# Stick-breaking scores of two heads in one step, alternating over the row halves

**Trace summary.** The page is one execution under the profiler, slowest core; times in us unless marked ns, Lnnn a source line. Parts: engine busy times, 40 slices in busy tenths (PEclk is TensorE's granted clock), DMA queues, the critical chain, the costliest instruction groups (busy, mean ns, idle before and its releaser), DMA issues. The chain is left out here.

```text
span 541.1 us, 7452 instructions; the slowest of 8 cores (527.1 to 541.1 us)
## 1 busy us (share of the span) xinstructions
PE 492.0 (91%) x2816; PEld 371.7 (69%) x2816; DVE 233.6 (43%) x535; ACT 199.9 (37%) x389; POOL 178.2 (33%) x221
## 2 busy tenths in 40 slices
PE   7999979999789999998899999879989888199995
PEld 6778758888668877887688888678677664033341
DVE  1257644534325439898563624250475370300001
ACT  3645232423425236446375631354605440100010
POOL 3767911646221315538133454343310300000000
PEclk9999979999969999999999999998999999589999
DMA  8958815022220123030228459977555999979993
GB/s 213 312 131 221 191 39 137 11 106 79 78 78 2 26 54 78 2 78 3 76 79 193 97 160 314 320 228 201 198 201 139 243 345 343 347 255 297 325 351 141
DMA packets 38518, 90.50 MB, mean 167 GB/s; under 512 B 9121, under 2 KB 19910, under 8 KB 33236
## 3 DMA queue, kind: packets, MB, share of 16 engines
q1 hardware_dynamic: 37972, 89.18, 55.3%
q0 software_dynamic: 224, 0.79, 0.5%
q10 hardware_dynamic: 288, 0.07, 0.1%
HBM read 87.63 MB, written 4.49 MB: 170 GB/s over the span
## 5 line engine op out<-in xcount | busy, mean ns | idle before, releaser
L1269 PE MATMUL psum<-WR,XT 128*128 128x512 f32 (+2 forms) x1140 | 272.1, 386 | 2.9 <-POOL WR L2559 2.9
L1269 PEld LDWEIGHTS psum<-WR,XT 128*128 128x128 f32 x1140 | 201.6, 192 | 35.7 <-POOL WR L2559 3.9
L2559 POOL TENSOR_TENSOR WR<-RAW,WR 128x256 fp32r<-128x256 f32 (+2 forms) x192 | 145.1, 784 | 189.1 <-ACT WR L1821 189.0
L1821 ACT ACTIVATE WR<-RAW 128x512 fp32r<-128x512 f32 (+2 forms) x96 | 54.2, 588 | 61.0 <-DMA RAW<-in_w_in_dram 36.9
L2592 POOL TENSOR_TENSOR own_st<-own_st,st 128x1 f32<-128x1 f32 (+1 forms) x5 | 2.9, 580 | 131.3 <-DVE own_st L2138 103.2
L1757 PE MATMUL psum<-own_weights,X 128*64 128x512 f32 (+1 forms) x192 | 41.4, 588 | 0.0
L1915 ACT ACTIVATE prob<-prob,st 128x256 f32<-128x256 f32 (+3 forms) x48 | 23.3, 525 | 34.6 <-DVE st L2290 28.9
L2592 POOL TENSOR_TENSOR st<-st 128x8 f32<-128x8 f32 (+1 forms) x14 | 23.0, 1640 | 26.3 <-DVE st L2206 24.3
L1757 PEld LDWEIGHTS psum<-own_weights,X 128*64 128x64 f32 x192 | 14.0, 143 | 24.9 <-issue 24.5
L1485 PEld LDWEIGHTS psum<-ones_up,probT 128*128 128x128 f32 x216 | 29.1, 196 | 2.6 <-DVE probT L957 0.4
L1485 PE MATMUL psum<-ones_up,probT 128*128 128x128 f32 x216 | 29.8, 280 | 0.0
(11 more groups left out here) (277 smaller groups left out, 626.8 us busy)
## 6 DMA issues: line engine op xcount, KB each, us to landing
own_weights<-in_own_weights_dram SPq DMA_DIRECT2D x41, 1024.0 KB, 17.9
RAW<-in_w_in_dram SPq DMA_DIRECT2D x7, 1024.0 KB, 5.0
RAW<-in_w_in_dram SPq DMA_DIRECT2D x13, 512.0 KB, 5.9
own_weights<-in_own_weights_dram SPq DMA_DIRECT2D x8, 768.0 KB, 14.3
RAW<-in_w_out_dram SPq DMA_DIRECT2D x4, 1024.0 KB, 6.4
RAW<-in_w_in_dram SPq DMA_DIRECT2D x4, 768.0 KB, 10.3
x_T_raw<-in_x_T_dram SPq DMA_DIRECT2D x8, 256.0 KB, 9.7
R<-in_x_dram SPq DMA_DIRECT2D x4, 512.0 KB, 14.5
```

The lines of the kernel that those rows point to most:

```text
L1269: last = pe.matmul(outp, stationary(x), moving(y), start=start and n == 0, stop=stop and n == 2)
L1821: act.activation(WR[:, s % RING, 0, 0:w], RAW[:, g % 2, q, 0:w], ACT.Copy).then_inc(w_hi, 1)
L2559: last = pool.tensor_tensor(WR[:, s % RING, 1, lo:hi], RAW[:, g % 2, q, lo:hi], WR[:, s % RING, 0, lo:hi].bitcast(F32), ALU.subtract)
```

**Timings so far.**

| | before |
|---|---|
| time, median of 3 | 540.47 us (539.62 to 541.83) |
| the profiled execution: its own time | 543.66 us |
| its span on the slowest core (core 6) | 541.1 us |
| TensorE matmul busy | 492.0 us, 91% |
| VectorE busy | 233.6 us, 43% |
| ScalarE busy | 199.9 us, 37% |
| GpSimd busy | 178.2 us, 33% |

**Task.**

```python
def stick_breaking_attention(q, k, v):
    ...
        z = jnp.einsum('bhqd,bhkd->bhqk', q_i, k).astype(jnp.float32) * ATTN_SCALE
        strict = pos[None, :] < t[:, None]
        log_keep = jnp.where(strict, jax.nn.log_sigmoid(-z), 0.0)
        suffix = lax.cumsum(log_keep, axis=3, reverse=True) - log_keep
        a = jnp.where(strict, jnp.exp(jax.nn.log_sigmoid(z) + suffix), 0.0)
        return jnp.einsum('bhqk,bhkd->bhqd', a.astype(v.dtype), v)
```

**Patch.** A step ZZ stands for the scores of heads h and h+1, h even. It waits for what either head's Z waited for, except the Z of its own first head, and ZZ steps of a pair follow each other by at least three quarters. On TensorE the matmuls of the two heads alternate, each into its own score bank; VectorE's two copies stay as they were, one after the other. The plan's numbers for sp, sp_b, F and OS are not changed.

```diff
 LAGS = {
-    ... ("Z", "qt"): 8, ("sp_b", "sp"): 1,
+    ... ("Z", "qt"): 8, ("Z", "Z"): 3, ("sp_b", "sp"): 1,
     ("Z", "F"): 2, ("gates1", "ev"): 1,
 }
+    if kind == "ZZ":
+        h, g = at
+        return [other for e in range(2) for other in follows(("Z", h + e, g)) if other[:2] != ("Z", h)]
...
         for g in range(3):
-            on(a + z_pace * g, ("Z", h, g))
+            if h % 2 == 0:
+                on(a + z_pace * g, ("ZZ", h, g))
             on(a + f + f_pace * g, ("F", h, g))
...
-                    for one in ([("S", step[1], step[2] + e, step[3]) for e in range(2)] if step[0] == "SS" else [step]):
+                    pairs_ = {"SS": lambda: [("S", step[1], step[2] + e, step[3]) for e in range(2)],
+                              "ZZ": lambda: [("Z", step[1] + e, step[2]) for e in range(2)]}
+                    for one in pairs_.get(step[0], lambda: [step])():
...
                     _, h, g = step
-                    wait_sc(step)
+                    if h % 2:
+                        continue
+                    wait_sc(("Z", h + 1, g))
...
-                    bank = SC[nth[step] % 2]
+                    banks = [SC[nth["Z", h + e, g] % 2] for e in range(2)]
+                    last = [None, None]
                     for j in KEYS[g]:
                         col = KEY_COLS[j] - GROUP_AT[g]
                         w = SEQ - P * j
-                        product(bank[:, col:col + w], lambda x: part_of(K1, "sb", h, x)[:, P * j:P * j + P],
-                                lambda y: part_of(Q1, "sb", h, y)[:, P * j:SEQ], True, True)
+                        for r, (x, y) in enumerate(((0, 0), (0, 1), (1, 0))):
+                            for e in range(2):
+                                last[e] = pe.matmul(banks[e][:, col:col + w], part_of(K1, "sb", h + e, x)[:, P * j:P * j + P],
+                                                    part_of(Q1, "sb", h + e, y)[:, P * j:SEQ], start=r == 0, stop=r == 2)
                         for part in range(2):
-                            last = half_mask(bank[:, col:col + P], 1, h % 2, part)
-                    last.then_inc(sc_in, 1)
+                            for e in range(2):
+                                last[e] = half_mask(banks[e][:, col:col + P], 1, e, part)
+                    for e in range(2):
+                        last[e].then_inc(sc_in, 1)
```

More of the change, by code:

```diff
@@ L195 @@
 LAGS = {
-    ("S", "qt"): 3, ("T", "S"): 2, ("O", "T"): 3, ("F", "sp_b"): 3, ("OS", "F"): 2, ("xt", "gx"): 1, ("Z", "qt"): 8, ("sp_b", "sp"): 1,
+    ("S", "qt"): 3, ("T", "S"): 2, ("O", "T"): 3, ("F", "sp_b"): 3, ("OS", "F"): 2, ("xt", "gx"): 1, ("Z", "qt"): 8, ("Z", "Z"): 3, ("sp_b", "sp"): 1,
     ("Z", "F"): 2, ("gates1", "ev"): 1,
@@ L300 @@
 ]
-RANK = {"gates1": -6, "logf": -4, "qb": -3, "C": -3, "qa": -2, "O": 0, "T": 1, "OS": 1.5, "F": 2, "sp_b": 2.5, "SS": 3, "Z": 3, "sp": 4, "gx": 4.2,
+RANK = {"gates1": -6, "logf": -4, "qb": -3, "C": -3, "qa": -2, "O": 0, "T": 1, "OS": 1.5, "F": 2, "sp_b": 2.5, "SS": 3, "ZZ": 3, "sp": 4, "gx": 4.2,
         "xt": 4.4, "qt": 4.5}
@@ L377, in ready @@
                     return False
-                pair = ("S" if step[0] == "SS" else step[0], other[0])
+                pair = ({"SS": "S", "ZZ": "Z"}.get(step[0], step[0]), other[0])
                 if pair in LAGS and q < given[other] + LAGS[pair]:
```

**Outcome.** Run time went up by 1.7%.

The changed kernel takes 550.12 us (median of 4 runs, 547.33 to 551.3) against 540.11 us before: 1.0172 times, 95% interval 1.0127 to 1.0218. The forecast was 542.7 us, at most 545.5.

A forecast was written before the change was run, and what follows sets the result against it. TensorE was taken to bound the kernel where the change acts: waits of 9.2 us, less 6.0 saved, less about 1 of small waits absorbed, make 2.2 us more, passed on whole: 542.7 us, between 539.5 and 545.5.

The forecast's parts named there:

- TensorE sets the pace: Stick-breaking steps between input projection quarters: TensorE is the bound, little of that stretch idle, each quarter 0.76 us.
- the end moves with this stage: What follows starts when this stage ends, so its 2.2 us more were passed on whole to the end.
- pairing saves 6.0 us of TensorE time: Score steps: two heads on alternate row halves cost no more than one, so four heads in two pairs save 6.0 us.
- the forecast's 3.0: A head's three score steps with their masks: about 3.0 us, from 1.02 us for the first and 1,280 columns against 512.
- the third score step of a pair comes too late for its chain: Before heads 0's and 2's first suffix products: chain near 11 us against 6.1 and 5.5 us work; waits 4.7 and 4.5.
- the new waits absorb about 1 us of small waits: On TensorE, the two new waits take in about 1 us of small waits, which is subtracted from the loss.
- a wait costs its own length: TensorE's two new waits, before heads 0's and 2's first suffix products, were counted as 9.2 us of loss.
- The strongest way to the other side: Scheduled gaps, stretched by other TensorE work, hide both waits; 6.0 us arrive at the end: 534.5 us.

**Why the kernel became slower, and where the prediction went wrong.**

The change makes TensorE, which sets the pace, wait twice for the chain behind the stick-breaking scores, 5.28 and 4.53 us, and each wait halves its granted clock for the work that follows, which costs another 4.3 us; the pairing saves only 6.0. The sum, 9.8 + 4.3 - 6.0 = 8.1 us, is the 8.6 us by which the stage from the first stick-breaking score step to the last suffix product grew, but for 0.5 us. Most of the rest belongs to the clock: the 4.3 us are read from a kernel with both waits filled by matmuls of no use, which has a further wait of 0.41 us, of the first head's output product for ScalarE, that the changed kernel does not have.

- **That TensorE sets the pace here, and that the end moves with this stage: right.** The stage, from the first stick-breaking score step to the last suffix product, grew from 72.64 to 81.27 us on the median core, the kernel by 1.0172 times 540.1 us, 9.3 us (6.9 to 11.8).
- **That pairing saves 6.0 us of TensorE time: right.** Two heads' steps of 512 columns take 1.02 us, as one head's did, and a pair's three steps 3.00 us (the 1.02 scaled by the columns alone, 1,280 against 512, is 2.55; the forecast's 3.0 rested on what it allowed for the masks). With only heads 2 and 3 paired, the stretch that lost head 2's scores shrank by 3.07 us. I read this saving as the alternation's, and that was half the truth: with the two heads put one after the other in the same step, not alternating, a pair takes 4.46 us, against 3.00 alternating and 5.98 singly. The Trainium skill, "TensorEngine Tiling (Array Packing)", Key Properties, says that different tiles of the array can load weights and multiply in parallel; the trace agrees, with six matmuls of 64 rows in 0.97 us where three took 0.96.
- **That the third score step of a pair comes too late for its chain, and TensorE waits about 4.7 and 4.5 us: right, a little short, and the second figure by luck.** It waited 5.28 and 4.53 us. By the prediction's own terms, a chain of near 11 us less 6.1 and 5.5 us of work, the waits would have been 4.9 and 5.5. Ahead of the first one the eight quarters took 5.7 us and not 6.1, with 10.9 us from the copies to the product; ahead of the second the work took 5.7 us, but the chain only 10.1, for VectorE's last two instructions ran 0.8 us shorter there. With heads 0 and 1 alone paired only the first wait was there and the kernel took 1.0055 times the time before (1.0026 to 1.0085); with heads 2 and 3 alone only the second, and 1.0085 times (1.0048 to 1.0122). With heads 0 and 1 alone, moving the third step forward cut the first from 5.28 to 2.59 us.
- **That the new waits absorb about 1 us of small waits that stood there before: wrong.** Those of 0.7, 0.6 and 0.8 us are all still there behind the new ones, at about the same length.
- **That a wait costs its own length: wrong, and this is the step that failed.** The forecast added up waits of 9.2 us less the 6.0 saved, less about 1 us, and has no term for the clock. Behind the first wait the clock stood at 0.50, two matmuls of 512 columns took 1.19 us instead of 0.62, and nine of the projection 3.59 us instead of about 2.3. With matmuls of no use put into both waits, as long as before, the clock stayed at 1.00 and that stage came back from 81.27 to 76.95 us; the kernel then took 1.0088 times the time before (1.0049 to 1.0128) instead of 1.0172. The Trainium skill, "TensorE: Matmul & The Clock Gate", What's actually happening, calls the throttled clock the default that activity releases, with two levels, 1.2 and 2.4 GHz; the trace agrees, with 1.00 ahead of the wait and 0.50 behind it.

With the measured terms in their places the forecast of 2.2 us more gains 0.6 for the waits, 1 for what was not absorbed and 4.3 for the clock, and becomes 8.1 us, or 548.2 us, inside the interval of the result and outside the range I gave. The strongest way to the other side, that other work stretches the gaps until they hide the waits, did not come about: the eight quarters ahead of the first wait took 5.7 us, with nothing between them.

**What to carry to other kernels.**

When two items are done in one step on the engine that sets the pace, the second item moves ahead of the first item's last part, so look at the first consumer: count the work that lies between that last part and the consumer, against the latency of the chain on the other engines. A new wait of TensorE is to be priced with the slow clock behind it: here 9.8 us of waits cost 14.1 or more. Matmuls of no use put into a wait show in one run how much of a loss is the wait and how much the clock.

**What the runs showed of the hardware that was not expected.**

Short waits of TensorE lowered the clock, and not on every core. With heads 0 and 1 alone paired and their third step moved forward, a wait of 2.59 us lowered it on seven of eight cores in one execution (with 1.38 us of waiting some 12 us earlier). On the eighth, with the same wait, it stayed up: there the two matmuls behind it took 0.70 us, against 0.90 to 1.19 elsewhere. Timeline of TensorE on that core, 7; on core 1 the nine matmuls of the last line took 4.05 us:

```profile
213.09 0.70 PE L1546 MATMUL psum<-soft_parts,suffix_sb 128*128 128x512 f32 x2 [2.59 <-DVE soft_parts L2381]
213.63 0.92 PE L1546 MATMUL psum<-soft_parts,tri_sb 128*128 128x384 f32 x6
214.39 2.29 PE L1280 MATMUL psum<-WR,XT 128*128 128x512 f32 x9
```

So the same wait costs a different amount from core to core: the stage from the first score step to the last suffix product was 73.37 us there and 76.21 on core 1. With the wait of 2.59 us filled as well, one core of eight had its clock fall already behind the wait of 1.38 us: the granted clock had a mean of 0.55 over 2 us there, and six matmuls took 2.72 us instead of 1.63. And after the same waits the slow clock does not last equally long: in the changed kernel the stretch from the first suffix product of head 0 to that of head 1 took 14.9 to 15.4 us from core to core.

The second: matmuls of two heads in different row halves that stand next to each other overlap without alternation, 1.36 us for two heads' first step against 2.04 singly.
